# Output projection and experts of a two-block transformer in one program block, with gathers of raw residual rows

**Profile.** How to read it: one execution, slowest core, us unless ns; L and a number is a source line. 1 busy time by engine, 2 the same in 40 slices (tenths; PEclk the granted TensorE clock), 3 DMA queues, 4 the chain that set the end, 5 groups by cost and what they waited for, 6 DMA issues and landing times. The chain is left out here.

```text
span 1329.3 us, 24569 instructions
## 1 busy us (share of the span) xinstructions
PE 1223.6 (92%) x10447; PEld 968.1 (73%) x10447; DVE 561.5 (42%) x1025; ACT 490.1 (37%) x873; POOL 155.9 (12%) x213
## 2 busy tenths in 40 slices
PE   5999999999979749999983899999999999999988
PEld 5787775699949725666541898888886678888888
DVE  2433563344355313333224633344428764553242
ACT  4324636603145301111112524555537654322230
POOL 4000004200000001111110001121200016300000
PEclk9999999999999969999996999999999999999989
DMA  4332100000029979999997166333307127223031
GB/s 160 109 103 82 32 1 0 9 5 3 4 64 359 365 287 406 418 417 419 418 414 273 50 176 130 91 96 96 95 1 103 58 55 265 64 64 95 0 111 48
DMA packets 93351, 197.63 MB, mean 149 GB/s; under 512 B 9854, under 2 KB 73948, under 8 KB 80316
## 3 DMA queue, kind: packets, MB, share of 16 engines
q1 hardware_dynamic: 87772, 185.58, 40.4%
q0 software_dynamic: 4896, 8.40, 1.7%
q10 hardware_dynamic: 576, 2.10, 0.4%
HBM read 186.58 MB, written 17.86 MB: 154 GB/s over the span
## 5 line engine op out<-in xcount | busy, mean ns | idle before, releaser
L1983 PE MATMUL hidden_ps<-w_gate,gathered_t 128*64 128x256 f32 x384 | 90.1, 388 | 0.3 <-DVE gathered_t L2060 0.3
L1983 PE MATMUL hidden_ps<-w_up,gathered_t 128*64 128x256 f32 x384 | 90.1, 388 | 0.0
L666 DVE TENSOR_TENSOR w_in_low<-w_in_raw,w_in_high 128x2048 fp32r<-128x2048 f32 x19 | 43.6, 2293 | 99.9 <-ACT w_in_high L658 99.9
L2904 PE MATMUL gate_ps<-block_in_high,gate_w_high 128*128 128x512 f32 x192 | 75.9, 395 | 1.0 <-PEq L2573 1.0
L2904 PE MATMUL gate_ps<-block_in_high,gate_w_low 128*128 128x512 f32 x192 | 74.9, 390 | 0.0
L2904 PE MATMUL gate_ps<-block_in_low,gate_w_high 128*128 128x512 f32 x192 | 74.8, 390 | 0.0
L1983 PEld LDWEIGHTS hidden_ps<-w_gate,gathered_t 128*64 128x64 f32 x384 | 51.5, 139 | 27.4 <-issue 1.7
L605 PE MATMUL u_ps<-mixer_in_high,w_in_high 128*128 128x512 f32 x160 | 63.6, 398 | 1.7 <-DVE w_in_low L666 1.7
L2419 POOL TENSOR_TENSOR qk_sq_low<-y_a_b,qk_sq_high 128x512 fp32r<-128x512 f32 x29 | 37.5, 1293 | 228.5 <-ACT qk_sq_high L2405 228.5
L2040 ACT ACTIVATE silu<-hidden_ps 64x256 f32<-64x256 f32 x32 | 12.0, 375 | 136.9 <-PE hidden_ps L1983 136.9
L605 PE MATMUL u_ps<-mixer_in_low,w_in_high 128*128 128x512 f32 x160 | 62.3, 389 | 0.0
(11 more groups left out here) (541 smaller groups left out, 3335.9 us busy)
## 6 DMA issues: line engine op xcount, KB each, us to landing
w_down<-exp_w_down_dram SPq DMA_DIRECT2D x27, 1024.0 KB, 26.0
w_gate<-exp_w_gate_dram SPq DMA_DIRECT2D x24, 1024.0 KB, 18.3
w_up<-exp_w_up_dram SPq DMA_DIRECT2D x24, 1024.0 KB, 20.3
w_in_raw<-w_in_dram SPq DMA_DIRECT2D x20, 1024.0 KB, 5.8
slot_scratch_and_keys<-w_in_dram SPq DMA_DIRECT2D x14, 1024.0 KB, 5.4
vb<-w_in_dram SPq DMA_DIRECT2D x6, 1024.0 KB, 5.8
gate_w_raw_odd<-w_in_dram SPq DMA_DIRECT2D x6, 1024.0 KB, 6.1
slot_scratch_and_keys<-exp_w_down_dram SPq DMA_DIRECT2D x5, 1024.0 KB, 26.7
```

The lines of the kernel that those rows point to most:

```text
L666: dve.tensor_tensor(self.part[1][self.at(n)], self.shaped(n), self.part[0][self.at(n)], ALU.subtract).then_inc(self.low, 1)
L1983: x = pe.matmul(g_bank[e % 2][a * CAP:(a + 1) * CAP, 0:DE], xT[e % 2][:, k, :], w[:, k, :], start=(k == 0), stop=(k == KC - 1))
L2904: m = pe.matmul(bank[n % NBANK][:, :], wts.parts(unit, k, w)[a], hT[b][:, k, :], start=(k == 0 and a + b == 0), stop=(k == KC - 1 and a == 1))
```

**Old kernel.**

| | before |
|---|---|
| median of 3 runs | 1328.87 us (1327.86 to 1337.52) |
| the profiled execution | 1331.05 us |
| its span | 1329.3 us |
| granted TensorE clock, mean | 0.973 of full speed |
| TensorE busy | 1223.6 us (92%) |
| VectorE busy | 561.5 us (42%) |
| ScalarE busy | 490.1 us (37%) |
| GpSimd busy | 155.9 us (12%) |
| DMA | 197.63 MB, mean 149 GB/s |

**Task.**

```python
h = h + concatenate([o_sb, o_rw], -1) @ w_out          # output projection, residual
xn = h * rsqrt(mean(h * h, -1) + 1e-6) * norm_ffn_g    # token factor, gain
# router: top-1 of 4 groups, top-2 of its 8 experts, weights combine[t, e]
for e in range(32):
    a = silu(xn @ w_gate[e]) * (xn @ w_up[e])          # 1024 -> 256
    y = y + combine[:, e:e + 1] * (a @ w_down[e])      # 256 -> 1024
h = h + y
...
# second block: rmsnorm, wide projection, banded and dilated attention, gates, output projection
```

**Modification.** The rows are no longer scaled before they are stored. The residual's copy in DRAM gets 16 more columns that hold the token factor, the gathers read that copy (rows of 1040 numbers), ScalarE makes a diagonal of the gathered factors, and the turning is a product of the gathered rows with this diagonal, for both experts of a pair at once, in place of sixteen transposes. The experts' code becomes five functions that the output projection's program block calls at its end, so there is one block and no barrier between them; the engines wait for the number of rounds by a semaphore. The order of some early weight loads changes.

```diff
             @block.sync
                     load_expert(sp, A, M, 2, 2)
+                    load_matrix(sp, A, M, "down", NBD - 1, NBD - 1)
...
                     load_matrix(sp, A, M, "down", EARLY, EARLY)
-                    load_matrix(sp, A, M, "gate", EARLY + 1, EARLY + 1)
                     sp.wait_ge(added, TT * NU)
                     sp.dma_start(kept[:, :, done:D], h[:, :, done:D]).then_inc(M["h_out"], 16)
-                    head.store_rows(sp)
+                    load_matrix(sp, A, M, "gate", EARLY + 1, EARLY + 1)
+                    head.store_factors(sp)
+                    load_matrix(sp, A, M, "gate", NBG - 1, NBG - 1)
+                    load_matrix(sp, A, M, "up", NBG - 1, NBG - 1)
                     sp.wait_ge(M["h_out"], 32)
                     load_matrix(sp, A, M, "gate", HOME, HOME)
                     load_matrix(sp, A, M, "up", HOME, HOME)
-                    sp.wait_ge(M["xn_in"], 16 * TT)
-                    load_matrix(sp, A, M, "gate", NBG - 1, NBG - 1)
-                    load_matrix(sp, A, M, "up", NBG - 1, NBG - 1)
+                    then.sync(sp)
...
     def scale(self, act):
-        for c in range(TT):
-            act.activation(self.rows[:, c, :], self.h[:, c, :], ACT.Copy, scale=self.rs[:, c:c + 1]).then_inc(self.scaled, 1)
+        act.activation(self.factors[:, :, :], self.rs[:, :].unsqueeze(2).to_broadcast([P, TT, ROW - D]), ACT.Copy).then_inc(self.scaled, 1)
...
-    def store_rows(self, sp):
-        for c in range(TT):
-            sp.wait_ge(self.scaled, c + 1)
-            sp.dma_start(self.M["xn_dram"][c * P:(c + 1) * P, :], self.rows[:, c, :]).then_inc(self.M["xn_in"], 16)
+    def store_factors(self, sp):
+        sp.wait_ge(self.scaled, 1)
+        sp.dma_start(self.M["h_dram"].rearrange("(c p) d -> p c d", p=P)[:, :, D:ROW], self.factors[:, :, :]).then_inc(self.M["factors_out"], 16)
...
     def open_round(self, pool):
-        pool.wait_ge(self.M["xn_in"], 16 * TT)
+        pool.wait_ge(self.M["h_out"], 32)
+        pool.wait_ge(self.M["factors_out"], 16)
         for i in range(GB):
             self.gather(pool, i, self.coming)
...
         def rounds(eng):
+            eng.wait_ge(M["counted"], 1)
             return eng.value_load(M["rounds"][0:1, 0:1], min_val=1, max_val=S // CAP)
-        with nc.Block() as block:
             def _(sp):
                 last = rounds(sp)
-                load_matrix(sp, A, M, "down", NBD - 1, NBD - 1)
...
-                            pool.wait_ge(turned, rnd * NE + 2 * (i - GB) + 2)
+                            pool.wait_ge(turned, rnd * NP + i - GB + 1)
...
-                def turn_tokens(rnd, e):
-                    i, at_half = e // 2, slice(e % 2 * CAP, (e % 2 + 1) * CAP)
-                    pe.wait_ge(x_in[i % GB], uses(rnd, i, GB, NP) * 16 + 16)
-                    pe.sem_inc(seen_pe)
-                    cols = pairs[i % GB][at_half, :].rearrange("c (p k) -> c k p", k=KC)
-                    for k in range(KC):
-                        x = pe.transpose(t_bank[e % 2][:, k * CAP:(k + 1) * CAP], cols[:, k, :], const["ident"][at_half, at_half])
-                    x.then_inc(turned, 1)
+            def turn_pair(rnd, i):
+                pe.wait_ge(diagonal, rnd * NP + i + 1)
+                pe.sem_inc(seen_pe)
+                if i:
+                    pe.wait_ge(t_st, rnd * NE + 2 * i)
+                cols = pairs[i % GB][:, 0:D].rearrange("c (p k) -> c k p", k=KC)
+                for k in range(KC):
+                    x = pe.matmul(t_wide[:, k * P:(k + 1) * P], cols[:, k, :], scale[:, i % 2, :], start=True, stop=True)
+                x.then_inc(turned, 1)
...
-                    turn_tokens(rnd, 0)
+                turn_pair(rnd, 0)
                     for e in range(NE):
-                        if e + 1 < NE:
-                            turn_tokens(rnd, e + 1)
+                    if e % 2 and e + 1 < NE:
+                        turn_pair(rnd, (e + 1) // 2)
                         gate_and_up(rnd, e)
...
+            def diagonal_of(rnd, i):
+                act.wait_ge(x_in[i % GB], uses(rnd, i, GB, NP) * 16 + 16)
+                act.sem_inc(seen_act)
+                act.activation(scale[:, i % 2, :], const["ident"][:, :], ACT.Copy, scale=pairs[i % GB][:, D:D + 1]).then_inc(diagonal, 1)
...
                     act.wait_ge(places_free, rnd + 1)
+                diagonal_of(rnd, 0)
                     for e in range(NE):
+                    if e % 2 == 0 and e + 2 < NE:
+                        diagonal_of(rnd, e // 2 + 1)
                         act.wait_ge(gu, rnd * NE + e + 1)
...
                 def store_tokens(rnd, e):
-                    dve.wait_ge(turned, rnd * NE + e + 1)
-                    dve.tensor_tensor(xT[e % 2][:, :, :], t_bank[e % 2][:, :].rearrange("p (k c) -> p k c", k=KC),
+                dve.wait_ge(turned, rnd * NP + e // 2 + 1)
+                dve.tensor_tensor(xT[e % 2][:, :, :], t_wide[:, :].rearrange("p (k h c) -> p h k c", k=KC, h=2)[:, e % 2, :, :],
                                       M["gain"][:, :].unsqueeze(2).to_broadcast([P, KC, CAP]), ALU.mult).then_inc(t_st, 1)
```

More of the change, by code:

```diff
@@ L1 @@
 import itertools
+from collections import namedtuple
 from contextlib import ExitStack
@@ L48 @@
 GB, YB = 2, 2
+ROW = D + 16
 LAG = 3
@@ L1414, in _, with out_projection @@
                     act.activation(rs[:, i % 2, :], rs[:, i % 2, :], ACT.Exp, scale=-0.5).then_inc(rstd, 1)
-def out_projection(nc, const, wts, xT, h, tag, out=None, early=None):
+def out_projection(nc, const, wts, xT, h, tag, out=None, early=None, then=None):
     NU = len(wts.cols)
@@ L1432, in out_projection @@
         banks = [s.ps(f"{tag}_ps{i}") for i in range(nb)]
-        head = None if early is None else Router(s, *early[0:2], const, h, xT, banks[4:6])
+        head = None if early is None else Router(s, *early[0:2], const, h, banks[4:6])
         x_high, x_low, ready, added, stored = (s.sem(f"{tag}_{n}") for n in ("x_high", "x_low", "ready", "added", "stored"))
@@ L1523, in _ @@
                     head.lists.product(pe, 0, head.at, head.t_bank)
+                    then.tensor(pe)
             @block.scalar
@@ L1542, in _ @@
                     head.scale(act)
+                    then.scalar(act)
             @block.gpsimd
@@ L1550, in _ @@
                     head.lists.open_round(pool)
+                    then.gpsimd(pool)
             @block.vector
@@ L1569, in _, with __init__ @@
                     head.choose(dve)
+                    then.vector(dve)
 class Router:
     MADE = 13
-    def __init__(self, s, A, M, const, h, room, spare):
+    def __init__(self, s, A, M, const, h, spare):
         self.A, self.M, self.const, self.h = A, M, const, h
@@ L1580, in __init__ @@
         self.lists = M["lists"]
-        self.rows = room[:, :, :].rearrange("p k t -> p (k t)").rearrange("p (c d) -> p c d", c=TT)
+        self.factors = s.sb("ffn_factor_rows", [P, TT, ROW - D])
         self.w = s.sb("router_w", [P, KC, NL])
@@ L1776, in choose @@
         step(dve.tensor_reduce(self.rf[:, :], self.steps[:, :], AX_X, ALU.add))
-        step(dve.tensor_copy(M["rounds"][:, 0:1], self.rf[:, :]))
+        dve.tensor_copy(M["rounds"][:, 0:1], self.rf[:, :]).then_inc(M["counted"], 1)
+        dve.wait_ge(M["counted"], 1)
 class Lists:
@@ L1786, in __init__ @@
         self.offs, self.placed = s.sb_right("place_offsets", [P, 2, NP]), s.sb_right("placed", [P, 2, NP])
-        self.pairs = [s.sb_right(f"gathered{j}", [P, D]) for j in range(GB)]
+        self.pairs = [s.sb_right(f"gathered{j}", [P, ROW]) for j in range(GB)]
         self.marked, self.less, self.listed, self.shifted, self.ready, self.taken = (
@@ L1821, in gather @@
     def gather(self, pool, i, places):
-        pool.indirect_dma_start(out=self.pairs[i % GB][:, :], out_offset=None, in_=self.M["xn_dram"],
+        pool.indirect_dma_start(out=self.pairs[i % GB][:, :], out_offset=None, in_=self.M["h_dram"],
                                 in_offset=bass.IndirectOffsetOnAxis(ap=places[:, i, 0:1], axis=0),
@@ L1849, in load_expert, with experts @@
         load_matrix(sp, A, M, name, j, e)
-def experts(nc, A, const, h, xn_dram, y_dram, M, T):
+ExpertStage = namedtuple("ExpertStage", "down_room sync gpsimd tensor scalar vector")
+def experts(nc, A, const, h, y_dram, M, T):
     with Scope(nc) as s:
@@ L1861, in experts @@
         s.sb("last_slot", [P, 2 * KC * DE])
-        wd.append(s.sb("w_down6", [P, FC, D]))
+        down_room = s.sb("w_down6", [P, FC, D])
+        scale = s.sb("token_diagonal", [P, 2, P])
         at = s.sb("at_place", [P, 2 * TT, CAP], F16)
@@ L1871, in experts @@
         y = [y_pairs[j // 2][j % 2 * CAP:(j % 2 + 1) * CAP, :] for j in range(2 * YB)]
-        t_bank = [s.ps(f"gathered_ps{j}") for j in range(2)]
+        t_wide = s.ps("gathered_ps", KC * P)
+        t_bank = [t_wide[:, j * 512:(j + 1) * 512] for j in range(2)]
         g_bank = [s.ps(f"hidden_ps{j}") for j in range(2)]
@@ L1876, in experts @@
```

(227 more changed lines are left out.)

162 lines of the change are left out of this document (removed).

**Forecast.** It took TensorE to be busy throughout the expert loop, with DMA near 420 GB/s. A start 6.7 us earlier and 0 to 2 us from turning end the loop 7 to 9 earlier: 1328.9 - 8 = 1320.9 us, predicted 1321 (1312 to 1329).

**Effect.** Run time went up by 2.0%.

| | before | after |
|---|---|---|
| median of 4 runs each | 1328.67 us (1327.86 to 1337.52) | 1357.61 us (1353.24 to 1359.41) |
| ratio | 1 | 1.0198, 95% interval 1.0146 to 1.0249 |
| span of the profiled execution | 1329.3 us | 1357.5 us |
| TensorE busy | 1223.6 us | 1265.9 us |
| DMA | 197.63 MB | 195.63 MB |

The change made the kernel 2.0% slower (1.5 to 2.5%).

A forecast was written before the change was run, and what follows sets the result against it.

The forecast's parts named there:

- the price of a turning instruction: Expert loop: 8 plain f32 products a pair, priced from the router's 16 instructions in 1.97 us; 2.0 us against 2.1.
- The strongest way to the other side: Turning: 128x128 weight loads not hidden behind 128 columns, 0.4 us a product, 18 us in all; less 7, 1340 us.
- The start of the loop: Before the expert loop: without row scaling and its store, turning starts near 477.5 us and not 484.2, 6.7 us less.
- the forecast's steps: To first turning: gather at about 468.3 us, 1.2 us on GpSimd, 8.2 to land, half a microsecond for the diagonal.
- What the earlier start is worth: End of the expert loop: 7 to 9 us earlier, and what follows moves along.
- The DMA slack of 2 to 4 us: Expert loop's weight stream: 2 MB less and the earlier seventh down matrix give 2 to 4 us of slack.

**Why the prediction was wrong.**

It said that the loop would begin 6.7 us earlier, that the new turning would cost nothing (2.0 us a pair against 2.1), and that the kernel would take 1321 us (1312 to 1329). It measured 1357.6, 2.0% above the kernel before.

**The main cause is the weight load of the turning product, which reads 128 f32 numbers at a distance of 32 bytes.** The turning went from 33.7 to 65.4 us, 31.7 more, and the expert loop from 220.8 to 252.2. With those weights side by side and all else as it is (features in the wrong order, for timing only), the turning took 34.5 us and the kernel 0.9982 of the time before (0.9961 to 1.0003). With the sixteen 64-row transposes back in place of the product, and ScalarE applying the factor to the gathered rows, it took 0.997 (0.995 to 0.999).

**The step that failed** is the price of a turning instruction. It was taken from the router's products, 0.123 us each, with one reservation: if 128 moving columns go as fast as 36. That was the wrong condition. With 128 columns and adjacent weights an instruction takes 0.128 us, so the columns cost almost nothing; the router's weights lie side by side, the turning's do not, and with the strided load an instruction takes 0.247 to 0.255 us, with 64 columns as with 128. The diff showed the distance, in the view of the gathered rows as (p k) with k of 8. The transposes before had the same view and were no warning: 128-row transposes with this very view start every 0.113 us.

**The strongest way to the other side** was named as unhidden weight loads, with 3.2 us a pair, 18 us more, and 1340 us. The engine and the instruction were right and the reason was not: load and columns do not add up (twice the loads with half the columns each cost 126.5 us for 65.4), the load itself is longer, 334 ns on average and not 191. The term was 31.7 us, not 18.

**The start of the loop was right.** From the last additions to the residual to the first turning the kernel needed 24.1 us and not 30.7, 6.6 less against 6.7 forecast. The close match has some luck in it: the forecast's steps, added up as they stand (468.3 + 1.2 + 8.2 + 0.5), give 478.2 and not 477.5, so 6.0. The gather went out 1.2 us after the list began to be written, where 0.6 was expected, and ScalarE began on its rows 8.4 us after the start of the gather, its time on GpSimd included. In the profiled execution of the kernel after, the last additions themselves came 2.8 us later. The six other kernels that begin with the same code had them between 452.3 and 456.8 us, so this part differs from one execution to the next; what makes it differ is open.

**What the earlier start is worth** was put too high, at 7 to 9 us. With adjacent weights, where the turning costs about what it did before (34.5 us and 33.7), the rest of the change is worth 0.2%, some 2 us, and the interval reaches below zero (-0.4 to 5 us); with the 64-row transposes it is 0.3%, about 4 us, in part for the cheaper turning. The DMA slack of 2 to 4 us that was counted on did not show. With cheap turning the loop takes 223 to 225 us, whether a pair costs 1.16, 1.6 or 2.2 us, longer than the 220.8 us before. TensorE began 3.6 to 8.0 us earlier than in the kernel before and ended its loop only 1.3 to 4.1 us earlier. DMA ran at 418 to 419 GB/s through the middle of each of these loops, the last weight matrix landed at 694.2 to 696.5 us (699.4 before), and the loop ended 5.7 to 7.2 us behind it (5.6 before). So the end of these loops follows the weights. That DMA is the floor is read from this and from loop times that do not follow TensorE's work; no run with fewer bytes was made. TensorE was close behind: with the transposes it waited 10.6 to 12.7 us ahead of down products, with weights 4 or 8 bytes apart at most 2.2 us, and there it was busy for 220.4 us of the loop, where the kernel before had 211.2.

The Trainium skill, SBUF — State Buffer, in its note on cachelines, says that strided reads run at full rate only while at least two accesses fall in one line of 16 bytes. The runs agree for the f32 product: a load lies at 192 to 196 ns at 4 and 8 bytes, and at 329 and 336 at 16 and 32. The same note says that f32 can be strided by 4 for free; there the measurement decides: 4 numbers are 16 bytes, and cost nearly all of it (64.1 us against 36.0 at 2 numbers and 65.4 at 8).

**What to carry to other kernels.**

Price a matmul by rows with the same layout of its stationary operand, not only the same shape: look at the view in the code, and at the mean of the weight load beside the product. Where an f32 operand has to be read with 16 bytes or more between numbers, a transpose against the identity costs a bit over a quarter of a product with a diagonal here (1.16 us against 4.09 for 128 rows of 1024 numbers), and an idle engine can apply the factor to the rows first (1.14 us of ScalarE a pair; the run that did so turned 64 rows at a time, 1.6 us a pair). And where an engine and the DMA engines end a loop together, count only a part of an earlier start: here 3.6 to 8.0 us gave 1.3 to 4.1.

**What the runs showed of the hardware.**

- The weight load of an f32 product of 128x128 and the median from one instruction's start to the next: 192 ns and 0.112 us with numbers side by side, 196 ns and 0.118 us at 8 bytes, 329 ns and 0.233 us at 16, 336 ns and 0.239 us at 32. Transposes of 128 rows: 193 ns and 0.113 us at 32 bytes, 141 ns and 0.109 us side by side.
- An f32 product stands in the trace as two instructions, each with its own load (256 for 128 products), a transpose as one (128). So the strided load is paid twice for a product.
- With two strided loads for every 128 columns (each product split in halves of 64) the granted clock was 0.83 through most of the loop, a mean between the levels of 1.2 GHz (0.5) and 2.4 GHz (1.00), though TensorE was busy for 100 of 100 us (600 to 700); with one such load for every 128 columns it was 1.00, the upper level, from 540 to 720 us. The strided loads were not slower for it (0.247 us against 0.255).
